# Queries sorted by residue while PSUM is read, norm statistics one step later, eight gates ahead of the sigmoids, the last tile in halves, and the next layer's first projections in the end of the MLP

**Profile.** The page is one execution under the profiler, slowest core; times in us unless marked ns, Lnnn a source line. Parts: engine busy times, 40 slices in busy tenths (PEclk is TensorE's granted clock), DMA queues, the critical chain, the costliest instruction groups (busy, mean ns, idle before and its releaser), DMA issues.

```text
span 2189.4 us, 38225 instructions; the slowest of 8 cores (2172.2 to 2189.4 us)
## 1 busy us (share of the span) xinstructions
PE 2063.8 (94%) x12748; PEld 1041.6 (48%) x12748; DVE 1024.8 (47%) x1632; ACT 872.3 (40%) x1578; POOL 704.5 (32%) x587
## 2 busy tenths in 40 slices
PE   4889988899999999999978999889999999999997
PEld 1456655344444444444445566554444444444443
DVE  4644367334435444444576535653353444444447
ACT  4568855423323111111356787562242311111114
POOL 2312244342423333333323123534244223333331
PEclk9899999999999999999999999999999999999998
DMA  8111112644442222222321100165434222222213
GB/s 218 31 27 20 18 19 75 171 77 71 75 94 39 39 39 39 39 40 39 106 85 30 31 17 17 19 172 109 77 71 80 54 39 39 39 39 39 39 20 154
DMA packets 20188, 133.94 MB, mean 61 GB/s; under 512 B 2440, under 2 KB 2568, under 8 KB 12752
## 3 DMA queue, kind: packets, MB, share of 16 engines
q0 software_dynamic: 12816, 85.99, 22.0%
q1 hardware_dynamic: 7184, 45.50, 6.1%
HBM read 200.68 MB, written 16.78 MB: 99 GB/s over the span
## 4 chain that ended last, share of the span: by engine, by line
PE 82%; DVE 5%; POOL 4%; issue 4%; DMA 2%; ACT 2%; SPq 1%; DVEq 0%; ACTq 0%; POOLq 0%
PE ps L1073 20%; PE ps L1082 19%; PE ps L1044 15%; PE ps L1064 5%; PE ps L909 4%; PE ps L1055 4%; PE ps L981 4%; PE ps L938 3%; POOL xT_sb L1326 2%; PE ps L1022 2%; DMA xT_sb<-xT 2%; POOL set L1326 2%; PE ps L884 1%; DVE tmpB L1190 1%; PE ps L920 1%
## 5 line engine op out<-in xcount | busy, mean ns | idle before, releaser
L1280 DVE TENSOR_TENSOR xT_sb<-ps,xT_sb 128x512 f32<-128x512 f32 x576 | 397.0, 691 | 547.9 <-PE ps L1082 418.9
L1343 POOL TENSOR_TENSOR set<-set 128x512 bf16<-128x512 bf16 x256 | 270.8, 1058 | 599.5 <-ACT set L1159 599.5
L1082 PE MATMUL ps<-set,wr 128*128 128x512 bf16 x2048 | 458.0, 379 | 1.3 <-DVE xT_sb L1280 1.3
L1073 PE MATMUL ps<-hT,wr 128*128 128x512 bf16 x2048 | 454.1, 379 | 1.3 <-DVE hT L1172 1.3
L1159 ACT ACTIVATE set<-ps 128x512 bf16<-128x512 f32 x256 | 152.8, 597 | 679.5 <-PE ps L1073 674.4
L1140 ACT ACTIVATE xT_sb<-ps 128x512 bf16<-128x512 f32 (+1 forms) x624 | 326.0, 547 | 187.2 <-PE ps L973 48.5
L1044 PE MATMUL ps<-hT,wr 128*128 128x512 bf16 x1536 | 367.2, 381 | 6.2 <-DVE tmpA L1275 3.5
L1082 PEld LDWEIGHTS ps<-set,wr 128*128 128x128 bf16 x2048 | 200.0, 98 | 244.3 <-issue 5.9
L1073 PEld LDWEIGHTS ps<-hT,wr 128*128 128x128 bf16 x2048 | 200.3, 98 | 243.4 <-issue 2.2
L1044 PEld LDWEIGHTS ps<-hT,wr 128*128 128x128 bf16 x1536 | 150.6, 98 | 187.5 <-issue 10.7
L909 PE MATMUL ps<-hT,wr 128*128 128x512 bf16 x768 | 222.4, 394 | 7.7 <-DMA wr<-wstream 5.9
(11 more groups left out here) (109 smaller groups left out, 2047.6 us busy)
## 6 DMA issues: line engine op xcount, KB each, us to landing
wr<-wstream POOLq DMA_DIRECT2D x42, 1024.0 KB, 8.0
wr<-wstream POOLq DMA_DIRECT2D x32, 960.0 KB, 8.3
wr<-wstream POOLq DMA_DIRECT2D x11, 768.0 KB, 7.6
xT_sb<-xT SPq DMA_DIRECT2D x16, 512.0 KB, 20.3
xT_sb<-xT SPq DMA_DIRECT2D x4, 2048.0 KB, 11.6
xspill<-xT_sb SPq DMA_DIRECT2D x4, 2048.0 KB, 7.6
xT_sb<-xspill SPq DMA_DIRECT2D x4, 2048.0 KB, 13.1
outT<-xT_sb SPq DMA_DIRECT2D x16, 512.0 KB, 2.7
```

The source lines that it names most:

```text
L1073: m = e.matmul(banks[s["bank"]][:, :], lhsT=wU[:, kc, s["j"] * 128:(s["j"] + 1) * 128], rhs=hT[:, kc, s["tt"] * 512:(s["tt"] + 1) * 512], ...
L1082: m = e.matmul(banks[s["bank"]][:, :], lhsT=wD[:, jj, s["co"] * 128:(s["co"] + 1) * 128], rhs=uT[s["ui"]][:, jj, :], start=jj == 0, stop=j ...
L1280: e.tensor_tensor(out=dst, in0=banks[s["bank"]][:, :], in1=dst, op=ALU.add).then_inc(sem["x"], C.up("x", i))
L1343: e.tensor_tensor(out=uT[s["ui"]][:, s["j"], :], in0=r, in1=r, op=ALU.mult).then_inc(sem["u"], C.up("u", i))
```

**Timings so far.**

| | before |
|---|---|
| median of 3 runs | 2184.89 us (2182.57 to 2186.66) |
| the profiled execution: its own time / span of its slowest core | 2190.95 us / 2189.4 us |
| spans of the eight cores | 2172.2 to 2189.4 us |
| TensorE matmul busy | 2063.8 us (94%) |
| VectorE / ScalarE / GpSimd busy | 1024.8 / 872.3 / 704.5 us |
| mean granted TensorE clock, slowest core | 0.975 |
| chain of waits: PE / DVE / POOL / issue / DMA / ACT | 82 / 5 / 4 / 4 / 2 / 2% |

**Reference program.**

```python
def hybrid_layer(x, mem, pos, ...):        # twice, then a final rms_norm
    z = rms_norm(x, g_mix) @ w_in          # q/k/v of 6 dilated heads, of 6 MoBA heads, q of 4 memory heads, 3 gates
    o_a = dilated_mixer(rope(q_a), rope(k_a), v_a)       # (window, dilation) = (128,1), (512,4), (2048,16)
    o_b = moba_attn(rope(q_b), rope(k_b), v_b)           # blocks of 256, own block and top 3 past ones
    o_m = memory_attn(q_m, rms_norm(mem, g_mem), w_mkv)
    y = sig(gate0) * (o_a @ w_pa) + sig(gate1) * (o_b @ w_pb) + sig(gate2) * (o_m @ w_pm)
    x = x + y @ w_o
    return x + square(relu(rms_norm(x, g_mlp) @ w_up)) @ w_down
```

**Change tried.** The queries of units 4 and 5 are sorted by residue when ScalarE and VectorE read them from PSUM (and VectorE reads the rope table in the same order), so that the adds read and write runs of adjacent elements. A statistics matmul is put after three squares instead of two. Five more gate groups stand ahead of the first sigmoid, eight in all, in eight banks; the weights of the mix's second channel tile are wanted for two of them. The denominators of branch A for tiles 0 and 1 are worked out ahead of the mix. In the MLP the last up projection (7, 3) stands behind the down projection (7, 2), and in layer 0 the q, k and v of layer 1's unit 0 for tiles 0 and 1 are put between the groups from there on. For that the MLP's hidden tiles move from set0 to oT. A down projection waits for each of its four hidden tiles separately. The norm of the memory tokens of layer 1 goes in the background of layer 0's MLP. The last tile of the last MLP is computed, normalized and stored in two halves of 256 tokens.

```diff
-def residues(row, tt, d):
-
-    return row.rearrange("p (r i) -> p i r", r=d)[:, tt * (512 // d):(tt + 1) * (512 // d), :]
+def by_residue(ap, d):
+
+    return ap.rearrange("p (i r) -> p r i", r=d)
...
+def residue_rows(row, tt, d):
+
+    return row.rearrange("p (r i) -> p r i", r=d)[:, :, tt * (512 // d):(tt + 1) * (512 // d)]
+
+
+def runs(ap, d):
+    return ap.rearrange("p (r i) -> p r i", r=d)
...
-    rings = {"S": (0, 1, 2), "O": (3, 4), "P": (5, 6), "G": (7,), "M": (0, 1, 2, 3, 4, 5, 6), "E": (5, 6, 7), "H": (0, 1, 2, 3, 4), "U": (0, 1, 2, 3), "D": (4, 5, 6)}
+    rings = {"S": (0, 1, 2), "O": (3, 4), "P": (5, 6), "G": (7,), "M": (0, 1, 2, 3, 4, 5, 6), "E": (5, 6, 7), "H": (0, 1, 2, 3, 4), "U": (0, 1, 2, 3), "D": (4, 5, 6), "V": (0, 1), "X": (2, 3)}
...
         for c in range(8):
+            if c >= 3:
+                stat(c - 3)
             si, free = ring["nq"].take()
-            sqs.append(add("sqr", src=src, l=l, c=c, tt=tt, n=n, slot=si, free=free, at=at(c)))
-            if c >= 2:
-                stat(c - 2)
+            sqs.append(add("sqr", src=src, l=l, c=c, tt=tt, n=n, off=off, slot=si, free=free, at=at(c)))
             yield
+        stat(5)
         stat(6)
         s = stat(7)
...
-        c = add("sqcp", of=s["id"], bank=b, slot=si, free=free)
+
+        d = DIL[u - 3] if u > 3 and which == 0 else 1
+        c = add("sqcp", of=s["id"], bank=b, slot=si, free=free, d=d)
         ta, fa = ring["tmpA"].take()
-        m = add("cosm", of=c["id"], l=l, tt=tt, bank=b, ta=ta, free=fa)
+        m = add("cosm", of=c["id"], l=l, tt=tt, bank=b, ta=ta, free=fa, d=d)
...
-        if u == 2:
+        if u == 2 and l == 0:
 
             for _ in norm_gen("mem", l, 0, 256, l * 3 + 1, (l, "mem"), lambda c: ("memload", l), to="P"):
-                yield 0.5
+                yield 1.5
...
+    def first_unit(l, wu, tt, to, tp, qover, vover, beside=2):
+
+        bg_flush(tt)
+        for step in first_groups(l, wu, tt, to, tp, qover, vover):
+            for _ in range(beside):
+                bg_step()
+            yield step
+
+    def first_groups(l, wu, tt, to, tp, qover, vover):
+        pk = yield from qk_group(l, 0, wu, tt, 1, qover, to)
+        pq = yield from qk_group(l, 0, wu, tt, 0, qover, to)
+        rope_add(pk, tp, "tmpC")
+        yield from v_group(l, 0, wu, 4 * tt, toks_of(0), tt, vover, to)
+        add("km", l=l, u=0, tt=tt)
+        rope_add(pq, tp, "tmpC")
...
-        now(first_unit(0))
-        now(first_unit(1))
+        if l == 0:
+            fq, fv = (), ()
+            now(first_unit(0, wu, 0, "M", "M", fq, fv))
+            second = first_unit(0, wu, 1, "M", "M", fq, fv)
+        now(second)
...
+        for c, t2, i in ((0, 1, 2), (0, 0, 0), (0, 1, 0), (1, 0, 1), (1, 0, 2)):
+            if (c, i) == (1, 1):
+                w_after = w_next(l, T_MIX + 1)
+            wc = w_after if c else wi
+            b, bfree = bank["H"].take()
+            for kc in range(0, 8, 2):
+                s = add("gate", l=l, half=0, c=c, t2=t2, i=i, wi=wc, bank=b, bfree=bfree, kc=kc)
+            ahead[(c, t2, i)] = (b, s["id"])
...
+        sums_of_A((0, 1))
         ylast, y1 = {}, {}
+        free_banks = deque()
         for half in range(2):
             for c in range(8):
-                if (half, c) == (0, 1):
+                if (half, c) == (0, 2):
                     sums_of_A((2, 3))
...
+        order = [("up", 0, 0)]
+        for g in range(8):
+            for tt in range(NT):
+                if (g, tt) == (7, 2):
+                    order += [("down", 7, 2), ("up", 7, 3)]
+                elif (g, tt) != (7, 3):
+                    nxt = (g, tt + 1) if tt < 3 else (g + 1, 0)
+                    order += [("up",) + nxt] if nxt != (7, 3) else []
+                    order += [("down", g, tt)]
+        order += [("down", 7, 3)]
...
+                if (g, tt) == (1, 0) and l + 1 < DEPTH:
+                    bgq.append(("mem", norm_gen("mem", l + 1, 0, 256, (l + 1) * 3 + 1, (l + 1, "mem"), lambda c: ("memload", l + 1))))
...
+                    uids.append(s["id"])
+
+                    for _ in range(3 if g == 7 else 1):
+                        bg_step()
+                    if turn_of_layer:
+                        next(turn_of_layer)
...
+                if (g, tt) == (7, 2) and l + 1 < DEPTH:
+
+                    wu = w_next(l + 1, T_UNIT, 1)
+                    fq, fv = (wo_end,), (last["pv"],)
+                    second = first_unit(l + 1, wu, 1, "X", "V", fq, fv, 0)
+                    turn_of_layer = chain(first_unit(l + 1, wu, 0, "X", "V", fq, fv, 0), second)
+                parts = ((0, 256), (256, 256)) if (l, g, tt) == (DEPTH - 1, 7, 3) else ((0, 512),)
+                for off, n, co in [(o, n, co) for o, n in parts for co in range(8)]:
+                    if (off, co) == (256, 0):
+
+                        at = dict(xat)
+                        bgq.append((tt, norm_gen("x", l, tt, 256, 0, None, lambda c, at=at: at[(c, 3)], final=True, off=0)))
...
+                    s = add("down", l=l, g=g, tt=tt, co=co, wi=wD, bank=b, bfree=bfree, ui=ui, uids=uids, xat=xat[(co, tt)], off=off, n=n)
                     xat[(co, tt)] = ("x", s["id"])
                     bank_left[b] = (xat[(co, tt)],)
                     left["u"][ui] = (("down", s["id"]),)
                     w_over(wD, "down", s)
-                    bg_step()
+                    for _ in range(2 if g == 7 and tt > 1 else 1):
+                        bg_step()
+                    if turn_of_layer:
+                        next(turn_of_layer)
...
+                        bgq.append((tt, norm_gen("x", l, tt, 256, 0, None, lambda c, at=at: at[(c, 3)], final=True, to="U", off=256)))
...
-        uT = [flat0[:, i * 2048:(i + 1) * 2048].rearrange("p (j t) -> p j t", j=4) for i in range(2)]
-        rT = [flat0[:, 4096 + i * 512:4096 + (i + 1) * 512] for i in range(2)]
+        uT = [oflat[:, 2048 + i * 2048:4096 + i * 2048].rearrange("p (j t) -> p j t", j=4) for i in range(2)]
+        rT = [oflat[:, 6144 + i * 512:6656 + i * 512] for i in range(2)]
...
-                    w.wait_ge("u", s["uid"])
                     w.all_of(s["bfree"])
                     for jj in range(4):
-                        m = e.matmul(banks[s["bank"]][:, :], lhsT=wD[:, jj, s["co"] * 128:(s["co"] + 1) * 128], rhs=uT[s["ui"]][:, jj, :],
+                        w.wait_ge("u", s["uids"][jj])
+                        m = e.matmul(banks[s["bank"]][:, 0:s["n"]], lhsT=wD[:, jj, s["co"] * 128:(s["co"] + 1) * 128],
+                                     rhs=uT[s["ui"]][:, jj, s["off"]:s["off"] + s["n"]],
...
-                    e.activation(out=sq[s["slot"]][:], in_=banks[s["bank"]][:, :], func=AF.Identity).then_inc(sem["sqcp"], C.up("sqcp", i))
+                    o, a = sq[s["slot"]][:], banks[s["bank"]][:, :]
+                    if s["d"] > 1:
+                        o, a = runs(o, s["d"]), by_residue(a, s["d"])
+                    e.activation(out=o, in_=a, func=AF.Identity).then_inc(sem["sqcp"], C.up("sqcp", i))
...
-                    e.tensor_tensor(out=tmpA[s["ta"]][:], in0=banks[s["bank"]][:, :], in1=rope[:, 0, s["tt"] * 512:(s["tt"] + 1) * 512],
-                                    op=ALU.mult).then_inc(sem["cosm"], C.up("cosm", i))
+                    o, a, b = tmpA[s["ta"]][:], banks[s["bank"]][:, :], rope[:, 0, s["tt"] * 512:(s["tt"] + 1) * 512]
+                    if s["d"] > 1:
+                        o, a, b = runs(o, s["d"]), by_residue(a, s["d"]), by_residue(b, s["d"])
+                    e.tensor_tensor(out=o, in0=a, in1=b, op=ALU.mult).then_inc(sem["cosm"], C.up("cosm", i))
...
-                    if s["u"] > 3 and s["which"] == 0:
-                        d = DIL[s["u"] - 3]
-                        dst = residues(sets[s["u"] % 2][0:64, 1, :], s["tt"], d)
-                        a, b = a.rearrange("p (i r) -> p i r", r=d), b.rearrange("p (i r) -> p i r", r=d)
+                    if d > 1:
+                        dst, a, b = residue_rows(sets[s["u"] % 2][0:64, 1, :], s["tt"], d), runs(a, d), runs(b, d)
```

More of the change, by code:

```diff
@@ L259, in bg_flush, with norm_gen @@
             bg_step()
-    def norm_gen(src, l, tt, n, gidx, ver, at, over=(), final=False, to="G"):
+    def norm_gen(src, l, tt, n, gidx, ver, at, over=(), final=False, to="G", off=0):
         b, bfree = bank[to].take()
@@ L283, in norm_gen @@
             if final:
-                s = add("out", c=c, tt=tt, r=r["id"], tb=tb)
+                s = add("out", c=c, tt=tt, r=r["id"], tb=tb, off=off, n=n)
                 left["tmpB"][tb] = (("outmul", s["id"]),)
@@ L394, in unit_fill @@
             yield from mem_kv(l, wmem[l])
+        for t0 in (8, 12):
+            yield from v_group(l, u, wi, t0, toks, 3, vover)
         if u == 1:
@@ L398, in unit_fill, with unit_cost @@
                     yield from qm_group(l, wqm[l], tt, ch)
[L399 to L403, removed]
+    def unit_cost(u, l=1):
```

(60 more changed lines are left out.)

44 lines of the change are left out of this document (24 added, 20 removed).

**Outcome.** The kernel now needs 1.2% less time.

The changed kernel takes 2158.61 us (median of 4 runs, 2157.96 to 2160.12), the one before 2185.07 us (median of 4): a ratio of 0.9881, 95% interval 0.9864 to 0.9898, or 26.5 us less. The profiled execution took 2160.12 us, and its slowest core spans 2158.6 us.

The account below looks back on a forecast made before the run. TensorE, busy 94% of the span, sets the end; its idle time and slow clock can be won. Terms 10 + 6 + 6 + 5 + 1 = 28 us, cut to 25, gave 2160 us, between 2143 and 2176.

Parts of the forecast that it names:

- the queries of the two strongly dilated units: Dilated units: unscattered adds save GpSimd about 39 us, of which only a part counts: 6 us for both layers.
- Eight gates ahead of the sigmoids: Start of the mix: eight gates ahead give TensorE work while sigmoids run; 3 us per layer, 6 in all.
- Projections of the next layer in the MLP's end: Layer boundary: two tiles' projections between the last MLP groups fill TensorE's idle time; 10 us won.
- the hole of about 13 us at the boundary: TensorE's idle time at the layer boundary, said to mostly close, VectorE being nearly full and keeping some; 10 us taken.
- interleaved projections held up by late norms: MLP's end: projections wait in TensorE's queue for VectorE's norms, holding up the MLP; about 2192 us, slower by over 0.2% 0.07.
- reads from PSUM by residue that cost more than the adds save: Strided PSUM reads on ScalarE and VectorE cost more than the adds save; about 2192 us, slower by over 0.2% 0.07.
- The last tile in halves: Kernel's end: statistics and multiplies behind the last matmul shrink to about half, less small-instruction cost; 5 us won.
- Later statistics and the memory norm in the MLP: Later statistics matmuls and the memory norm moved into the MLP: 1 us won together.
- The discount: Sum of 28 us cut to 25 us less, since such waits often only move.

**Why the total came out as forecast, by terms that did not.**

The forecast was 2160 us and the measurement 2158.6 us, but most terms of the sum were wrong, by up to 17 us each, and cancelled by luck. The stretches below are read from the traces before and after, and from kernels with one part changed.

**Main cause: the queries of the two strongly dilated units, sorted while PSUM is read.** The prediction gave them 6 us; they are worth 24.0 us of the 26.5. The changed kernel with the sorting alone undone took 2184.7 us, the time of before within the noise (ratio 0.9973, 0.9936 to 1.001), and its stretches from the projections of the unit dilated by 4 to the first gate took 96.3 and 96.4 us in the two layers, against 84.3 and 84.4 with the sorting. This term was mis-sized in two ways.
- It was priced on GpSimd alone. GpSimd's scattered adds were sized well (4.2 us each estimated, 4.23 to 4.46 measured). But VectorE's scattered adds took 2.43 to 2.55 us where runs take 0.69, which the prediction did not look up. With VectorE's alone scattered both stretches together took 19.0 us more; with GpSimd's alone, 9.7 us more; with both, 24.0.
- Only the idle time of one 10 us window was counted, and not the clock. In layer 0's stretch TensorE's idle time fell from 11.8 to 4.3 us, and the other 4.6 us came off the time of the same 761 matmuls, at a granted clock of 1.00 for 0.95. With GpSimd's adds alone scattered the idle time was 8.7 us and the clock stayed at 1.00; with VectorE's alone it was 10.8 us at 0.96.

**Eight gates ahead of the sigmoids.** Forecast 6 us, measured 9.1 us (118.3 to 113.8 and 118.0 to 113.4 us). The mechanism, work for TensorE while sigmoids run, agrees with the trace: in layer 0 of the kernel before, on core 3, the gate matmuls waited once for VectorE to free a bank (line that waited, releaser: us in total, times, longest),

```profile
PE ps L1044 <- DVE tmpA L1275: 3.5, 1, 3.5
```

and in the changed kernel that wait is gone, and the granted clock over the stretch rose from 0.97 to 1.00. No run took this part away alone.

**Projections of the next layer in the MLP's end.** Forecast 10 us won; the stretch across the layer boundary got 5.1 us longer. With this part and its order and norm steps put back as before, and all else changed, the kernel took 2152.5 us, and that stretch 112.7 us instead of 119.2: it costs 6.5 us. The step that failed is that the hole of about 13 us at the boundary, where VectorE works and TensorE stands, would mostly close. What filled it was taken from a place where VectorE was just as full: it is busy 71.1 us of the stretch before and 70.1 after, and TensorE now waits 5.9 us in ten pieces for banks that VectorE's adds into x free, which it did not do before. Of the two ways to a slower kernel that the prediction named, interleaved projections held up by late norms is real: with one background step of a norm a group, TensorE waited 11.5 us for them, and the kernel took 2169.8 us. The changed kernel avoids that by two and three steps a group. The other, reads from PSUM by residue that cost more than the adds save, did not come: VectorE was busy 19 us less in all.

**The last tile in halves.** Forecast 5 us won; measured 6.9 us lost between group 7 and the end. What comes behind the last down projection did shrink, even by more than said (11.0 us for 20.1 on core 3; the last eight multiplies took 3.25 us for 5.39). The prediction weighed only that, and not the matmuls ahead of it, whose banks wait 6.9 us for VectorE, which has the output multiplies of the tiles before in its queue. With the whole old end put back (order, norm steps and whole tile), the stretch took 88.1 us instead of 93.3, and the kernel 2150.3 us. The traces split the loss: the last tile's down projections take about 15.5 us in halves for 8.4 whole, and the new order holds them up by 2.3 us. The denser norm steps hold them up by 6.7 us more and take 9.8 us off the end; with one step a group the stretch took 96.2 us, and 20.8 us of it still came behind the last down projection. So most of what was gained behind it came from the denser steps, not from the halves. No run took the halves or the order away alone.

**Later statistics and the memory norm in the MLP.** Forecast 1 us won; in layer 1 the stretches from the second to the fifth attention unit's projections got 5.2 us shorter. They hold the place that the memory norm left; the MLP of layer 0, where it now runs, got 0.8 us longer. Neither share was tried alone.

**The discount.** The sum was cut from 28 to 25 us "since such waits often only move". They did move, at the boundary and at the end, and there the sum was 27 us too high (15 and 12). That the total held is luck: by the stretches of the two traces, the sorting (23.0 us less, 17 more than said), the mix (3) and the statistics and memory norm (4) made up for 24 of it, and the discount for the rest.

**What the scattered adds cost, and why.** The two engines' adds of one query tile go side by side. GpSimd's starts 0.04 us after VectorE's, reads the other half of the same two buffers, and ends 1.12 to 1.16 us after it when both write runs (1.79 us beside 0.69). With VectorE's add alone scattered it takes 3.07 us beside VectorE's 2.49, though its own form is unchanged. The Trainium skill, SBUF — State Buffer, in "SBUF: two separate sides", says that a VectorE instruction with two SBUF inputs and a GpSimd instruction that reads SBUF share a pair of ports, and that the one that starts first has it for its whole length. The trace agrees in direction, and not in full: with a full block GpSimd's add would have ended at least 1.1 us after VectorE's again (an estimate from the pairs that write runs), and in all 16 pairs on core 3 it ended 0.60 to 0.65 us after it.

**What to carry to other kernels.**

Where two engines write two halves of one scattered result, put the reordering where the data is read anyway, and price both engines' instructions and what each adds to the other's, not the longer one alone. Before filling a hole of TensorE from the stage ahead, look at the engine that made the hole: if it is as full in that stage, the wait moves to the stage ahead and breaks up into short pieces. Check each term of a sum on its own stretch, from one landmark to the next in both traces: here a total within 2 us hid terms that missed by 17, 15 and 12 us, and with the old boundary or the old end put back the kernel was 6 and 8 us faster still (both together were not tried).

**What the runs showed of the hardware that I had not expected.**

- Writing 512 bf16 elements scattered, at steps of 1024 bytes (dilation 4) or 256 bytes (dilation 16), takes VectorE 2.43 to 2.55 us for 0.69, and GpSimd 2.98 to 3.16 us for 1.79 beside a VectorE add of 0.69 us; the step makes little difference.
- Reading float32 from PSUM at a step of 64 bytes (the queries of unit 5, dilated by 16) cost ScalarE nothing: 0.59 us either way. VectorE's cosine multiplies of the queries of unit 4 (dilated by 4) kept 0.69 us, while those of unit 5's took 1.08 us. One of the two multiplies there reads PSUM in order and only the bf16 rope table by residue, and it took 1.05 to 1.17 us, so the table's step of 32 bytes is the likely cause, against 8 bytes in unit 4; no run tried it alone. The Trainium skill, SBUF — State Buffer, in "Door 1: The DMA port swizzle", gives SBUF lines of 16 bytes, of which each needs at least two accesses in a row for full bandwidth. The trace agrees: a step of 8 bytes has two elements in a line and cost nothing (0.69 us), a step of 32 bytes has one and took 1.05 to 1.17 us.

VectorE's multiplies by the cosine in a stretch of unit 5's queries in the changed kernel, and in one of unit 4's (duration in ns, least, median and most):

```profile
L1261 DVE TENSOR_TENSOR tmpA<-ps,rope_sb x2: 1075/1078/1081, 337.5 to 341.7; 128x512 f32<-128x512 f32 x2
```

```profile
L1261 DVE TENSOR_TENSOR tmpA<-ps,rope_sb x3: 692/692/693, 291.8 to 299.2; 128x512 f32<-128x512 f32 x3
```
